# A two-layer hybrid decoder step on eight cores: the sample chain beside the S5 gates, gate exponentials as a later step, and the S5 output gate two blocks ahead

## What was changed

Four things move in the order of steps, and two waits are added.

1. In an mLSTM block's projections the three exponentials leave `p_mi` on ScalarE and become a step of their own, `p_me`, behind `mq 1` and the first value projection `mv 0`, which moves ahead of `mk 0`.
2. `ms 1` moves from the ninth period to the eighth (the last with S5 steps beside it), behind `x_tr`.
3. The S5 gates become part of the list that `XS` is woven with, one `XS` step behind each of its first 14 steps; the query step `xs` now stands behind the first gate. It gets the wait for the G weights on TensorE and the wait for the last mLSTM output (`mixed(l, 1)`) on ScalarE. The rest of `XS` is woven with the rest of the attention.
4. `s5_out` of blocks 0 and 1 both stand ahead of `s5_sample` and of the first `out`, and each half of `out b` is followed by `s5_out` of block b + 2 instead of b + 1.

```
-ML_P = [("mf",), ("mq", 0), ("mi",), ("mq", 1), ("mk", 0), ("mk", 1), ("mv", 0), ("mv", 1), ("mo", 0), ("mo", 1), ("gate", 0), ("gate", 1)]
+ML_P = [("mf",), ("mq", 0), ("mi",), ("mq", 1), ("mv", 0), ("me",), ("mk", 0), ("mk", 1), ("mv", 1), ("mo", 0), ("mo", 1), ("gate", 0), ("gate", 1)]
...
         units[-2][1:1] = of([("ms", 0)])
+        units[-2][6:6] = of([("ms", 1)])
         yield from weave(sum(units[NBLK:2 * NBLK], []), of(S5))
         yield from units[-1][0]
-        yield "ms", l, 1
         yield from units[-1][1]
-        for b in range(NBLK):
-            yield "s5_gate", l, b
...
-        yield from weave(xa, of(XS))
-        for fo in range(2):
-            yield "s5_out", l, 0, fo
+        xa = [("s5_gate", l, b) for b in range(NBLK)] + xa
+        yield from weave(xa[:14], of(XS[:14]))
+        yield from weave(xa[14:], of(XS[14:]))
+        for b in range(2):
+            for fo in range(2):
+                yield "s5_out", l, b, fo
         yield "s5_sample", l
         for b in range(NBLK):
             for hf in range(2):
                 yield "out", l, b, hf
-                if b + 1 < NBLK:
-                    yield "s5_out", l, b + 1, hf
+                if b + 2 < NBLK:
+                    yield "s5_out", l, b + 2, hf
...
         def xs(l, i):
             R.rotate([4, 5])
+            e.wait_ge(*Wt.ready("G", l))
...
-        def p_mi(l, g, b):
+        def p_me(l, g, b):
             e.wait_ge(*S.mlg.at(l, b))
             e.activation(out=F[3], in_=F[3], func=AF.Exp).then_inc(*S.mle.up(l, b))
...
         def xs(l, i):
+            e.wait_ge(*mixed(l, 1))
             evac(("xsq", l), xpr, bk(("xsq", l))[0:NS, 0:256])
```

More of the change, by code:

```diff
@@ L1468, in s5_sample @@
                 evac(key, sst[:, fo, :], bk(key)[:, 0:NS], AF.Sigmoid)
-        steps = dict(norm_a=norm_a, norm_b=norm_b, norm_s=norm_s, memkv=memkv, p_rv=p_rv, p_gate=p_gate, p_mf=p_mf, p_mi=p_mi, p_mq=p_mq, p_mv=p_mv,
+        steps = dict(norm_a=norm_a, norm_b=norm_b, norm_s=norm_s, memkv=memkv, p_rv=p_rv, p_gate=p_gate, p_mf=p_mf, p_me=p_me, p_mq=p_mq, p_mv=p_mv,
                      p_mo=p_mo, x_tr=x_tr, x_inter=x_inter, x_sqr=x_sqr, x_xo=x_xo, x_mean=x_mean, x_var=x_var, rs=rs, ms=ms,
```

## The program it belongs to

```
for l in range(2):                               # on x (2048, 1024) of a prompt, and on 16 samples with caches
    h = rmsnorm(x) @ w_in                        # 3336 columns: four head groups
    ret  = head_norm(retention(q, k, v))         * silu(g_ret)
    ml   = head_norm(mlstm(q, k, v, i, f) * sigmoid(o)) * silu(g_ml)
    y    = gelu(s5(u));  s5o = y * sigmoid(y @ w_glu)    * silu(g_s5)
    xa   = softmax(q @ mem_k.T / 8) @ mem_v      * silu(g_xa)     # 256 memory tokens
    x    = x + concat(ret, ml, s5o, xa) @ w_out
y = rmsnorm(x)
```

## Baseline

| | us |
|---|---|
| median of 3 runs | 1277.52 (1275.99 to 1283.58) |
| profiled execution, device time | 1266.32 |
| its span on the slowest core (core 0) | 1264.8 |
| spans of the 8 cores | 1244.8 to 1264.8 |
| granted TensorE clock, mean of a core | 0.838 to 0.848 of full |
| ScalarE table loads | 101 in all |

### One profiled run, no edit

One profiled execution on the slowest core, in us unless ns is written; L12 is line 12 of the kernel. 1 busy time (PEld: TensorE's weight loads), 2 busy tenths in 40 slices (PEclk: granted clock), 3 DMA queues, 4 the chain that ended last, 5 costly groups with the idle time before them and its releaser, 6 DMA issues.

```text
span 1264.8 us, 19096 instructions; the slowest of 8 cores (1244.8 to 1264.8 us)
## 1 busy us (share of the span) xinstructions
PE 878.1 (69%) x6700; PEld 429.8 (34%) x6700; DVE 752.1 (59%) x1395; ACT 491.0 (39%) x730; POOL 159.8 (13%) x178
## 2 busy tenths in 40 slices
PE   0358975877777885549596966776878696727782
PEld 0124533443433532214243533343334432203331
DVE  0254569757877347665644577657787518585554
ACT  0341342434445563512541241343445364522432
POOL 2000000044200044000010000015210016110000
PEclk9878978988999697859897887889898697767787
DMA  9923163200012675371492263200010595341313
GB/s 180 251 74 115 51 134 34 37 8 1 2 18 35 130 117 173 133 166 67 147 250 89 66 150 34 34 4 7 1 18 2 113 107 124 111 166 67 132 68 135
DMA packets 85692, 112.23 MB, mean 89 GB/s; under 512 B 10016, under 2 KB 55264, under 8 KB 84576
## 3 DMA queue, kind: packets, MB, share of 16 engines
q1 hardware_dynamic: 55344, 72.77, 19.4%
q0 software_dynamic: 30256, 38.24, 18.4%
HBM read 105.55 MB, written 26.91 MB: 105 GB/s over the span
## 4 chain that ended last, share of the span: by engine, by line
PE 40%; DVE 24%; issue 12%; ACT 9%; DMA 9%; POOL 3%; SPq 2%; DVEq 1%; ACTq 0%; POOLq 0%
PE ps L675 15%; PE ps L1026 8%; DMA s_mix<-ck 6%; DVE s_F L1484 4%; PE ps L681 4%; DVE s_wch L1484 3%; POOL s_F L2156 2%; PE ps L700 2%; DVE s_hnT L1492 2%; PE ps L890 2%; DVE s_F L1885 2%; SPq L2233 2%; DMA s_bifs<-bifs 2%; PE ps L693 1%; ACT L1183 1%
## 5 line engine op out<-in xcount | busy, mean ns | idle before, releaser
L675 PE MATMUL ps<-s_hnT,s_wch 128*128 128x512 bf16 x1536 | 396.8, 415 | 38.4 <-ACT s_qb L1183 22.7
L675 PEld LDWEIGHTS ps<-s_hnT,s_wch 128*128 128x128 bf16 x1536 | 153.9, 105 | 246.1 <-issue 110.2
L1183 ACT ACT_TABLE_LOAD x80 | 102.6, 1283 | 146.0 <-PE ps L675 71.3
L1026 PE MATMUL ps<-s_mix,s_wch 128*128 128x512 bf16 x512 | 128.3, 415 | 16.1 <-DVE s_mix L1484 11.9
L1183 ACT ACTIVATE s_F<-ps 128x512 f32<-128x512 f32 (+2 forms) x100 | 62.4, 675 | 110.2 <-PE ps L980 56.4
L681 PE MATMUL ps<-s_wch,s_hnT 128*128 128x260 bf16 (+1 forms) x512 | 72.9, 299 | 27.3 <-DVE s_wch L1484 15.1
L1026 PEld LDWEIGHTS ps<-s_mix,s_wch 128*128 128x128 bf16 x512 | 53.2, 105 | 87.4 <-issue 37.6
L1484 DVE TENSOR_TENSOR s_F<-ps,s_F 128x512 f32<-128x512 f32 x80 | 51.2, 685 | 52.3 <-PE ps L675 34.4
L681 PEld LDWEIGHTS ps<-s_wch,s_hnT 128*128 128x128 bf16 x512 | 52.1, 106 | 41.8 <-issue 29.4
L2132 POOL DMA_DIRECT2D s_wch<-w_in x14 | 12.6, 900 | 386.5 <-PE ps L796 228.0
L1484 DVE TENSOR_TENSOR s_ET<-ps,s_kf 128x512 bf16<-128x512 f32 x64 | 41.1, 684 | 29.8 <-PE ps L796 28.2
(11 more groups left out here) (309 smaller groups left out, 1435.4 us busy)
## 6 DMA issues: line engine op xcount, KB each, us to landing
s_wch<-w_in POOLq DMA_DIRECT2D x12, 1024.0 KB, 12.2
s_F<-c_rope SPq DMA_DIRECT2D x8, 1024.0 KB, 5.8
s_mix<-ck POOLq DMA_DIRECT2D x16, 512.0 KB, 6.0
s_mix<-cv POOLq DMA_DIRECT2D x16, 512.0 KB, 6.3
s_hnT<-xT SPq DMA_DIRECT2D x2, 2048.0 KB, 13.2
s_xb<-xT SPq DMA_DIRECT2D x2, 2048.0 KB, 20.0
s_F<-xT SPq DMA_DIRECT2D x2, 2048.0 KB, 23.8
s_mix<-xT SPq DMA_DIRECT2D x2, 2048.0 KB, 25.4
```

Of the source, the lines that this page charges most:

```text
L675: ins = e.matmul(ps[:, :], lhsT=wb[:, kt, c0:c0 + 128], rhs=hnT[:, kt, ts(b)], start=(kt == 0), stop=(kt == 7))
L1026: ins = e.matmul(ps[:, :], lhsT=wo[:, kt, cc(dt_ % 4)], rhs=mix[:, kt, ts(b)], start=(kt == 0), stop=(kt == 7))
L1183: e.activation(out=out, in_=in_, func=func, **kw).then_inc(*R.emptied(key))
```

## Timing with the edit

Run time went down by 3.6%.

The changed kernel takes 0.9643 of the time before, 95% interval 0.9536 to 0.975. That is 1231.9 us against a median of 1277.52 before, 45.6 us less (by the interval 32 to 59, as it rests on two executions of 1229.09 and 1237.63 us); 1229.5 was forecast. Executions in which one die has a lower granted clock do not enter the ratio, so the plain median of the three runs, 1280.67 us, is no measure: in two of them the four cores of one die had 0.74 to 0.77, the other die 0.84 to 0.85. Timed again later it had 0.9645 (0.9593 to 0.9697). Its profiled execution took 1237.63 us, with a span of 1236.1 on core 7.

What follows compares the result with a forecast made beforehand. No engine bounds the whole span; VectorE is full in the cross attention, where the sample chain ends the stage. 10 + 19 + 5 + 14 = 48 us, from 1266.3 to 1218, or 1229.5 against the median; range 1208 to 1256.

Steps and rivals of the forecast that it cites:

- A: mLSTM periods: gate exponentials as a later step save about half of VectorE's 18.4 us wait, 10 us; bounds 0 and 18.
- B: Cross attention: samples' query and key chunks come earlier, so the first key product starts sooner, 19 us; bounds 6 and 32.
- C: End of the sample chain: last softmax transpose and first value product come first, 5 us over both layers; bounds 0 and 11.
- D: Output projection: S5 output gate two blocks ahead, net 7 us a layer, 14 in all; bounds -7 and 18.
- one of the prediction's own signs of being wrong: mLSTM periods: a long wait of the last v projection for the k evacuation would show the gate exponentials' term wrong.
- the DMA engines' full stretch: Before the first key product: engines busy 1.01 from 432 to 456, so the chunk comes only 9.6 and 9.2 us sooner.
- R3: Rival, samples' loads: they overlap freely, so the earlier samples give 32 us and the time is 1216.5; chance 0.08.
- the key stage keeps its 36 us: Cross attention: behind the first product VectorE's order of reduces and state steps hardly changes, so the key phase stays 36 us.
- The start cost: Output projection: VectorE does block 1's two pairs of products ahead of `s5_sample`, 3.7 us a layer, with nothing covering it.
- R1: Rival, first key chunk: w_out loads delay the S5 round trip, chunk gains 3 us a layer, time 1242; chance 0.17.
- R2: Rival, mLSTM periods: VectorE bounds them, so moving ScalarE's step gives 0 and the time is 1239; chance 0.14.
- R4: Rival, cross attention: attention's own work ends the stage at a clock below 0.6, 17 us a layer slower; chance 0.03.

Runs made afterwards that it cites:

- a_alone: The kernel before with only the gate exponentials as a later step and the first v projection ahead of k: ratio 0.9973 (0.9942 to 1.0004).
- value_first: Changed kernel with block 2's first attention product and two value products ahead of block 3's query projection: 0.9555 of the kernel before, median 1219.8 us.
- wout_later: Changed kernel with the two w_out loads behind the loads of the first two value chunks: 0.9582 of the kernel before, median 1232.01 us.

## Looking back

### Why the prediction was right, and where it was not

The sum was 48 us and the change gave 45.6. That the two agree so well is in part luck, as the total is better than its terms. A and B with C were sized too big and D too small: alone they gave 3, 17 and 19 us, 39 in all, where 10, 24 and 14 were forecast.

**A, 10 us.** In the mLSTM periods it is 10 us, as the 18.4 us of the earlier trace rows at one half. Late next was what the text named, the last v projection: its wait of 17.1 us is one of the prediction's own signs of being wrong here, and yet these periods got shorter. But by itself the part gave 3 us. This is the term that was sized too high; some 3 of the missing 7 us are seen in the third retention period, ahead of the stretch that the prediction looked at, and the rest is open.

**B, 19 us.** The step that failed is that the DMA engines' full stretch would hold the first chunk. Its time from w_out's issue to product was 26.4 us before and is 26.2 now (414.61 to 440.85), and in layer 1 29.8 and 27.7 (981.94 to 1009.66): it moved as a whole, as in R3, and the query decided. The first product came 16 to 18 us sooner a layer, not 9.5, which is the 16 us that the prediction names for this case. The second failed step was that the key stage keeps its 36 us. It got 7 to 17 us longer over both layers, as the third chunk now waits: that chunk's load stands nowhere in the prediction. It is also the place where the moved w_out is paid. Its halves had landed by 426 and 435, before the third chunk was issued at 443.74, but they had slowed the S5 stores and so pushed the state load behind them (issued at 438.59) into the third chunk's time.

The rule of the Trainium skill ("DMA: Bandwidth & Descriptors", section Issuing engines are not separate DMA queues) says that loads from different engines go through the same 16 DMA engines and interleave. The sum that was made with it, 19 us, was too low for the first chunk, which took no longer than before. For the third the trace agrees with it: a share of 1.01 from 441 to 461, and a shorter wait once w_out is out of the way.

**C, 5 us.** The first value product came 5.6 us sooner behind the COPY of the softmax, as forecast (5.7). What failed is the price behind it: the wait was put at 2.8 us and was 5.46, and the second product came no sooner. From the last key reduce to it, it is 29.2 us now and was 26.6 (median over cores and layers). So the 3 us a layer did not come by this path. B and C together were forecast at 24 us and gave 17 alone.

**D, 14 us.** The start cost, 3.7 us a layer, measured 3.5. TensorE's wait before `s5_sample` grew by only 1.9 us, as block 1's gate matmuls fill the rest. The gain of 10.7 measured 14.6. On the slowest cores some 3 of the missing 4 us are seen behind the waits that were listed: the halves that ran at a lower clock behind one (in layer 1 the last block's first half took 9.21 us and now runs at 7.0, as the 13.98 us for 64 show), S5 gate matmuls that moved ahead of the projection, and 1.3 us at the last norm. Net 19 to 22 us instead of 14.

**The rivals.** R1 is out: the first product came 16 to 18 us sooner a layer, not 3. R2's mechanism is out, as the mLSTM periods got 9.7 us shorter, but its price, that A is worth nothing in the whole time, is not excluded by a_alone (its interval reaches 1.0004). R3 was right on the first chunk and wrong on its worth, since the gain was taken again 20 us later. R4's price did not come: the clock was 0.86 in the key stretch and 0.68 in the value stretch, not below 0.6. A part of its mechanism, VectorE waiting for attention work that runs at a lower clock, did come, for about 8 us a layer, which value_first took back.

### What to carry to other kernels

When a transfer's release moves, ask not only for the first tile but for the one whose load is issued behind it: here the first key product came 16 to 18 us sooner a layer, and the third then waited 8 to 12 us (median over the cores) for its chunk. A load that is needed 150 us later belongs behind those that are needed next. When two chains share an in-order engine, a step that comes early is worth little until the step behind it on that engine is free as well: two value products and one attention product moved by hand gave 14 to 17 us of a stage. And one core is a small sample: what ended the wait for the first product in the kernel before was the load on the slowest core, and ScalarE in 9 of the 16 cases of all cores.

### What the hardware showed unexpectedly

The time between issue and landing of the first two key chunks did not grow (24.8 us before, 20.4 now, on the profiled cores), though 2 MB of w_out, the S5 results and their reload shared the DMA engines with them at a share of 0.89. Most of that time is the place behind w_out: in wout_later, where no w_out load is issued ahead of it, the first chunk landed after 4.1 us (median over the cores). The small transfers paid: the eight 64 KB parts of the S5 result took 2.1 us from issue to landing before, 9.5 us in the changed kernel, and 2.3 us in wout_later (DMA views of 410 to 430, 414 to 441 and 426 to 445).

```profile
yd<-s_xb SPq DMA_DIRECT2D x8, 64.0 KB, 2.1
```

```profile
yd<-s_xb SPq DMA_DIRECT2D x8, 64.0 KB, 9.5
```

```profile
yd<-s_xb SPq DMA_DIRECT2D x8, 64.0 KB, 2.3
```
